# A conditioned hybrid trunk layer on eight cores: where w_ada is used, how weights and x lie in memory, and how wide the xBC filter works

## The edit

- The host stores every weight matrix as blocks `[128, 2048]`, each partition's 8 KB in one run, and x as four tiles `[128, 4096]`, 16 KB in one run per partition. The block sizes and what lands in the ring are the same. yT is stored in the same tiled form.
- `mod`: only blocks 0 to 7 of w_ada (sh1, sc1) come first. The other 16 follow the dt blocks in the list, and scan chunk c uses one of them: 16 matmuls on PE right behind C·B, in the same PSUM bank, and one small DVE addition behind the C·B mask (`modl`). `p_cb` is now raised by these matmuls. The derived values are formed behind the scan. POOL issues one block per chunk.
- x: all four tiles have a buffer of their own, so no load waits for a use.
- u: ACT does channel groups 0 to 2 of each tile, DVE groups 3 to 7 (`u_act`, `u_dve`); ACT's first copy of stage 3 waits for all of u.
- The filter works in 24 units of (group, half of 1024 tokens), with two PSUM banks each and three units in PSUM; the groups 8 to 11 (B and C) come first, their first halves before their second. The last three columns of a first half go to the second half's `pre` by way of POOL (`hist`, `pl_t`, `pl_h`). All samples collect in bank 7 and are filtered once behind the last unit, in 8 DVE operations on 192 columns.

```diff
-        B_ADA = [addblk(w_ada_d, 0, c * 256) for c in range(24)]
-        B_XBC = [addblk(w_in_d, 0, 4096 + c * 256) for c in range(6)]
-        B_DTX = [addblk(wdtx_d, 0, c * 256) for c in range(4)]
+        B_ADA = [addblk(w_ada_d, c) for c in range(8)]
+        B_XBC = {c: addblk(w_in_d, 16 + c) for c in (4, 5, 0, 1, 2, 3)}
+        B_DTX = [addblk(wdtx_d, c) for c in range(4)]
+        B_ADA += [addblk(w_ada_d, c) for c in range(8, 24)]
...
+        UNITS = [(kx, h) for h in range(2) for kx in (8, 9, 10, 11)] + [(kx, h) for kx in range(8) for h in range(2)]
```

On PE, stage 3, and in the scan:

```diff
+            for u, (kx, h) in enumerate(UNITS):
+                b, cc = B_XBC[kx // 2], kx % 2
+                pe.wait_ge(*loaded(b))
+                for i in range(2):
+                    t = 2 * h + i
+                    if u in (0, 4):
+                        pe.wait_ge(u_act, 3 * (t + 1))
+                        pe.wait_ge(u_dve, 5 * (t + 1))
+                    if u >= 3 and i == 0:
+                        pe.wait_ge(tap, 3 * (u - 3) + 3)
+                    last = mm(pe, pb[2 * (u % 3) + i], [(col(b, kk, cc), Uv[:, kk, t * 512:(t + 1) * 512]) for kk in range(8)])
+                last.then_inc(mm_x, 1)
...
-                    last.then_inc(p_cb, 1)
+                    b = B_ADA[8 + c]
+                    pe.wait_ge(*loaded(b))
+                    for cc in range(2):
+                        mm(pe, pb[1][:, 384 + cc * 32:384 + cc * 32 + 17], [(col(b, kk, cc), cTb[:, kk, :]) for kk in range(8)]).then_inc(p_cb, 1)
```

On DVE, u and the filter:

```diff
+            for i in range(4):
+                dve.wait_ge(d_xin[i], 16)
+                for kk in range(3, 8):
+                    ts(Uv[:, kk, i * 512:(i + 1) * 512], xin3[i][:, kk, :], mod[:, 8 + kk, 0:1], mod[:, kk, 0:1], op0=ALU.mult, op1=ALU.add).then_inc(u_dve, 1)
...
+            for u, (kx, h) in enumerate(UNITS):
...
+                dve.wait_ge(c0_ok, u + 1)
+                if u >= 2:
+                    dve.wait_ge(silu, u - 1)
+                stt(c1, prb[:, 1:1025], w(1), c0).then_inc(tap, 1)
+                dve.wait_ge(tap, 3 * u + 1)
+                stt(c0, prb[:, 2:1026], w(2), c1).then_inc(tap, 1)
+                dve.wait_ge(tap, 3 * u + 2)
+                stt(c1, PS[:, (u % 3) * 1024:(u % 3 + 1) * 1024], w(3), c0).then_inc(tap, 1)
```

On ACT, the filter:

```diff
+            for u, (kx, h) in enumerate(UNITS):
+                act.wait_ge(mm_x, u + 1)
...
+                A(pre[SLOT[u]][:, 3:1027], PS[:, (u % 3) * 1024:(u % 3 + 1) * 1024]).then_inc(pre_ok, 1)
...
+                A(ctmp[u % 2][0], pre[SLOT[u]][:, 0:1024], AF.Identity, scale=vecs[:, V_SCW + kx:V_SCW + kx + 1]).then_inc(c0_ok, 1)
+                if u >= 1:
+                    silu_of(u - 1)
```

On POOL, the loads within the filter, behind it, and within the scan:

```diff
+                if u in (7, 11, 15, 19):
+                    b = B_XBC[4] + 5 + (u - 7) // 4
+                    load_blocks(pool, b, b + 1)
+            load_blocks(pool, B_XBC[4] + 9, B_DTX[3] + 5)
...
+                if c < 15:
+                    b = B_DTX[3] + 5 + c
+                    load_blocks(pool, b, b + 1)
```

More of the change, by code:

```diff
@@ L59, in build_program @@
     sts_d = din("sts", [NS, 16, 64, 128])
[L60 to L65, removed]
+    w_ada_d = din("w_ada", [24, 128, 2048])
+    w_in_d = din("w_in", [22, 128, 2048])
+    w_dt_d = din("w_dt", [128, 128])
+    wdtx_d = din("wdtx", [4, 128, 2048])
+    w_out_d = din("w_out", [8, 128, 2048])
+    w_up_d = din("w_up", [16, 128, 2048])
+    w_down_d = din("w_down", [16, 128, 2048])
     vecs_d = din("vecs", [128, NV])
     cst_d = din("consts", [128, NC_])
-    yT_d = dout("yT", [1024, T])
+    yT_d = dout("yT", [4, 128, 4096])
     ysT_d = dout("ysT", [1024, NS])
@@ L269, in load_blocks @@
                     pool.wait_ge(*used_up[b - NSLOT])
-                pool.dma_start(out=wslot(b)[:, :, :], in_=blocks[b]).then_inc(d_w[b % NSLOT], 16)
+                pool.dma_start(out=wslot(b)[:].rearrange("p k c -> p (k c)"), in_=blocks[b]).then_inc(d_w[b % NSLOT], 16)
         def pe_program(pe):
             pe.wait_ge(c_act, 1)
-            for c in range(48):
+            for c in range(16):
                 b, cc = B_ADA[c // 2], c % 2
@@ new lines, in dve_program @@
+            dve.wait_ge(d_stsc, 16)
+            wk = lambda k: bc(vecs[:, V_SCW + k * 12:V_SCW + (k + 1) * 12].unsqueeze(2), [128, 12, NS])
+            tt(cs_a, stsc[:, :, :, 0], wk(0), ALU.mult).then_inc(cs_ok, 1)
+            for k in range(1, 4):
+                if k == 3:
+                    dve.wait_ge(xsc, 1)
+                if k > 1:
+                    dve.wait_ge(cs_ok, 2 * k - 1)
+                tt(cs_b, stsc[:, :, :, k] if k < 3 else nscs_sb[:, :, :, 2], wk(k), ALU.mult).then_inc(cs_ok, 1)
+                dve.wait_ge(cs_ok, 2 * k)
+                tt(cs_a, cs_a, cs_b, ALU.add).then_inc(cs_ok, 1)
@@ L1288, with tiles @@
     wdtx = np.ascontiguousarray(np.repeat(w_in[:, 5632:5648], 64, axis=1))
+    def tiles(w, n):
+        c = w.shape[1] // n
+        return np.ascontiguousarray(w[:, :c * n].reshape(8, 128, c, n).transpose(2, 1, 0, 3)).reshape(c, 128, 8 * n)
+    w_ada_t, w_in_t, wdtx_t, w_up_t = tiles(w_ada, 256), tiles(w_in[:, :5632], 256), tiles(wdtx, 256), tiles(w_up, 256)
+    w_dt_t = np.ascontiguousarray(w_in[:, 5632:5648].reshape(8, 128, 16).transpose(1, 0, 2)).reshape(128, 128)
+    w_out_t = np.concatenate([tiles(w_out[h * 1024:(h + 1) * 1024], 256) for h in range(2)], axis=0)
+    w_down_t = np.concatenate([tiles(w_down[h * 1024:(h + 1) * 1024], 256) for h in range(4)], axis=0)
     in_maps = []
@@ L1295 @@
         in_maps.append({
-            "xT": np.ascontiguousarray(x_prompt[b].T),
+            "x": tiles(x_prompt[b].T, 512),
             "xsT": np.ascontiguousarray(x_sample[js, 0, :].T),
@@ L1301 @@
             "sts": np.ascontiguousarray(state_ssm[0, js]),
-            "w_ada": w_ada, "w_in": w_in, "wdtx": wdtx, "w_out": w_out, "w_up": w_up, "w_down": w_down,
+            "w_ada": w_ada_t, "w_in": w_in_t, "w_dt": w_dt_t, "wdtx": wdtx_t, "w_out": w_out_t, "w_up": w_up_t, "w_down": w_down_t,
             "vecs": vecs, "consts": consts,
@@ L1308 @@
     R = res.results
-    y_prompt = np.stack([R[b]["yT"].T for b in range(8)]).astype(np.float32)
+    y_prompt = np.stack([R[b]["yT"].reshape(4, 128, 8, 512).transpose(0, 3, 2, 1).reshape(T, 1024) for b in range(8)]).astype(np.float32)
     y_sample = np.concatenate([R[b]["ysT"].T for b in range(8)], axis=0)[:, None, :].astype(np.float32)
```

244 lines of the change are left out of this document (108 added, 136 removed).

## What the kernel has to compute

```python
mod = c @ w_ada + b_ada                       # w_ada: 1024 x 6144
sh1, sc1, g1, sh2, sc2, g2 = split(mod, 6)
u = x * (1 + sc1) + sh1
gb, gc, hv, z, xbc, dt_raw = split(u @ w_in)  # 1024 x 5648
y_conv = group_rms_norm(gb * causal_dwconv(gc * hv, conv_w))          # 3 taps
xs, bm, cm = split(silu(causal_dwconv(xbc, ssm_conv_w) + ssm_conv_b)) # 4 taps, 1536 channels
y = ssd_chunked(xs, softplus(dt_raw + dt_bias), a, bm, cm)            # chunks of 128 tokens
y_ssm = group_rms_norm((y + D * xs) * silu(z))
m = concat(y_conv, y_ssm) @ w_out
x = layer_norm(alpha * x + (1 + g1) * m)
v = x * (1 + sc2) + sh2
x = layer_norm(alpha * x + (1 + g2) * (relu(v @ w_up) ** 2 @ w_down))
```

## Where the time went without the edit

| | |
|---|---|
| time, median of 2 runs | 1904.97 us (1904.17 to 1905.76) |
| span of the profiled execution, slowest core | 1904.4 us (cores 1890.5 to 1904.4) |
| busy: PE, DVE, ACT, POOL | 65%, 45%, 32%, 17% of the span |
| DMA | 93.22 MB written, 121.15 MB read from memory |

### One profiled run, no edit

How to read it: one execution, slowest core, us unless ns; L and a number is a source line. 1 busy time by engine, 2 the same in 40 slices (tenths; PEclk the granted TensorE clock), 3 DMA queues, 4 the chain that set the end, 5 groups by cost and what they waited for, 6 DMA issues and landing times.

```text
span 1904.4 us, 22983 instructions; the slowest of 8 cores (1890.5 to 1904.4 us)
## 1 busy us (share of the span) xinstructions
PE 1245.9 (65%) x7250; PEld 647.4 (34%) x7360; DVE 862.2 (45%) x1380; ACT 617.0 (32%) x1131; POOL 322.1 (17%) x327
## 2 busy tenths in 40 slices
PE   0116762555445544422488776998689999999994
PEld 0112221434334333200133332444334444444443
DVE  0005775444444434366545444245234444444476
ACT  0027664343333433300144343155240210302354
POOL 1210001312122122122100000033120000000044
PEclk9998886777777777655599998998899999999997
DMA  9991115000000000255702222401405232232122
GB/s 191 143 189 19 23 23 74 12 1 1 1 1 1 1 1 1 56 130 123 111 1 34 34 34 32 149 1 34 55 1 67 34 45 34 35 43 34 14 77 101
DMA packets 146533, 93.22 MB, mean 49 GB/s; under 512 B 7280, under 2 KB 134512, under 8 KB 146416
## 3 DMA queue, kind: packets, MB, share of 16 engines
q0 software_dynamic: 94640, 47.22, 21.0%
q1 hardware_dynamic: 34880, 36.14, 6.5%
q10 hardware_dynamic: 16896, 8.39, 1.9%
HBM read 121.15 MB, written 17.82 MB: 73 GB/s over the span
## 4 chain that ended last, share of the span: by engine, by line
PE 43%; DVE 18%; issue 13%; ACT 11%; DMA 9%; POOL 4%; DVEq 1%; ACTq 1%; POOLq 0%; another core or an unknown queue 0%; SPq 0%
PE pb L42 38%; DVE s_R L753 10%; ACT s_R L509 10%; DVE s_R L761 7%; DMA s_wr<-w_ada 6%; PE pb L382 4%; POOL s_R L1145 1%; POOL s_R L1136 1%; ACT s_U L509 1%; DMA s_wr<-w_in 1%; DMA s_R<-xT 1%; PE pb L372 1%; DMA s_wr<-w_up 1%; POOL s_U L1173 1%; DVE s_R L757 1%
## 5 line engine op out<-in xcount | busy, mean ns | idle before, releaser
L42 PE MATMUL pb<-s_R,s_wr 128*128 128x512 bf16 (+2 forms) x2969 | 534.2, 336 | 28.3 <-DMA s_wr<-w_up 14.0
L42 PE MATMUL pb<-s_U,s_wr 128*128 128x512 bf16 (+1 forms) x1481 | 294.7, 351 | 105.3 <-DVE s_R L761 37.6
L42 PEld LDWEIGHTS pb<-s_R,s_wr 128*128 128x128 bf16 x3024 | 255.2, 98 | 305.5 <-issue 36.9
L753 DVE TENSOR_TENSOR s_R<-pb,s_R 128x512 f32<-128x512 f32 (+3 forms) x256 | 187.4, 753 | 281.4 <-ACT s_R L509 149.2
L509 ACT ACTIVATE s_R<-pb 128x512 f32<-128x512 f32 (+4 forms) x278 | 163.7, 596 | 371.0 <-PE pb L382 151.8
L42 PEld LDWEIGHTS pb<-s_U,s_wr 128*128 128x128 bf16 x1504 | 126.9, 102 | 254.8 <-issue 144.3
L761 DVE SCALAR_TENSOR_TENSOR s_R<-s_R,s_vecs 128x512 f32<-128x512 f32 (+2 forms) x208 | 147.6, 710 | 140.3 <-ACT s_R L509 131.2
L761 DVE SCALAR_TENSOR_TENSOR s_R<-pb,s_mod,s_R 128x512 f32<-128x512 f32 (+1 forms) x168 | 120.9, 723 | 176.6 <-PE pb L42 161.5
L509 ACT ACTIVATE s_U<-pb 128x512 f32<-128x512 f32 (+1 forms) x160 | 78.3, 511 | 322.3 <-PE pb L42 318.4
L509 ACT ACTIVATE s_R<-s_R 128x512 f32<-128x512 f32 (+7 forms) x205 | 125.3, 611 | 170.9 <-DVE s_R L753 160.4
L42 PE MATMUL pb<-s_R,s_cst 128*128 128x512 f32 (+3 forms) x212 | 100.7, 622 | 119.7 <-DVE s_R L757 98.2
(11 more groups left out here) (108 smaller groups left out, 940.1 us busy)
## 6 DMA issues: line engine op xcount, KB each, us to landing
s_R<-xT SPq DMA_DIRECT2D x7, 2048.0 KB, 21.2
s_wr<-w_ada POOLq DMA_DIRECT2D x24, 512.0 KB, 18.1
s_wr<-w_in POOLq DMA_DIRECT2D x18, 512.0 KB, 11.3
s_R<-sts SPq DMA_DIRECT2D x32, 256.0 KB, 4.0
nss<-s_R ACTq DMA_DIRECT2D x32, 256.0 KB, 3.6
s_wr<-w_up POOLq DMA_DIRECT2D x16, 512.0 KB, 6.0
s_wr<-w_down POOLq DMA_DIRECT2D x16, 512.0 KB, 5.4
yT<-s_R SPq DMA_DIRECT2D x3, 2048.0 KB, 7.0
```

The source lines that it names most:

```text
L42: last = pe.matmul(out, lhsT=l, rhs=m, start=(i == 0), stop=(i == len(pairs) - 1))
L753: return dve.tensor_tensor(out=out, in0=in0, in1=in1, op=op)
```

## Forecast, written ahead of the run

Memory waits bound the start; no engine is full in the filter, and the scan is a chain through four engines. Terms -83.1 - 55.7 + 1 + 5 - 7 - 4 = -143.8 from 1904.4 gave 1761 us, range 1738 to 1790.

## On the chip

Faster: a run takes 6.7% less time than it did.

| | before | after |
|---|---|---|
| median, us | 1904.97 | 1777.0 (1774.65 and 1779.35) |
| ratio | | 0.933, 95% interval 0.930 to 0.936 |
| span of the profiled execution, slowest core | 1904.4 | 1777.4 |

Timed again, three executions of the changed kernel gave 1773.6, 1773.6 and 1777.9 (0.931, interval 0.929 to 0.933). The forecast was 1761 with 1738 to 1790 around it: 1777 is inside, 16 us above the point.

A forecast was written before the change was run, and what follows sets the result against it.

The forecast's parts named there:

- Part 1, start: Start up to ACT's first filter copy: 19.8 MB at 330 GB/s, copy at 72.9 instead of 155.96 us, -83.1.
- x is there by then, as it had the larger share of the rate: Start: x, at 190 or more of some 300 GB/s read, has landed when u is computed, so no wait.
- Rival E: Start: with w_ada getting the larger share, mod is ready at 45, x last at 62; -8, 1753 us; chance 0.09.
- Part 2, filter: Filter: 24 units of 1024 tokens at 4.0 us, bound by DVE, 98.5 us instead of 154.2, -55.7.
- rival B: Filter: PE at 1.2 GHz becomes the bound, 7.0 to 7.4 us a unit; +72 or more, 1833 us; chance 0.06.
- Part 3, dt: Between filter and scan: the last dt block is issued late with a w_ada block right behind; +1, between 0 and 4.
- Part 4, scan: Scan: moved w_ada matmuls cost 0.3 us per chunk, +5 in all, bounds 0 and 1.0 a chunk.
- Rival C: Scan: moved matmuls paid in full, 1.0 us per chunk and more at the first; +11, 1772 us; chance 0.12.
- Part 5, later loads: Convolution and MLP: longer runs shorten waits for w_in, -7 (-2 to -10), and w_up, -4 (-1 to -8).
- Rival A: Start and later loads: long runs give nothing, start at 276 GB/s, +12, later gains shrink by 8; 1781 us; chance 0.14.
- main case: Whole kernel: every term as forecast, long runs at 330 GB/s in the start; 1761 us, chance 0.57.
- Rival D: Weight loads: a contiguous block is spread over few of 16 DMA engines; 2320 us at 29 us a block; chance 0.02.

The follow-up runs named there:

- second profile: The changed kernel run again unchanged and profiled: 1773.6 us, ratio 0.931.
- cT and loads: Changed kernel with cT and xs in one run per partition, and the first w_up blocks and last dt block issued earlier: 1754.6 and 1755.3 us.
- cT alone: Changed kernel with cT and xs stored in one run per partition, loads issued as before: 1766.2 us, ratio 0.925.
- x first: Changed kernel with the four x tiles issued right behind cT, ahead of xs and the state tables, small runs kept: 1772.3 us, ratio 0.929.
- filter begun on half of u: Changed kernel with contiguous cT and xs, first four filter units not waiting for all of u, x tiles 3 and 4 issued later: 1765.7 us.
- all together: Changed kernel with contiguous cT and xs, filter started on the first half of u, w_up and last dt block issued earlier: 1755.1 us, ratio 0.920.

## Afterwards

### Why the prediction was right, and where it was not

- **Part 1, start.** The bytes were right: the eighth block is used at 62.4 us on average over the cores (forecast 62), DVE's u operations took 9.24 / 20 = 0.46 (0.47), and where x is in time the first copy comes at 73.3 (72.9). The step that failed is "x is there by then, as it had the larger share of the rate". That share was read from a kernel whose weights had short runs. With long ones x is asked for some 9 us later and comes late on several cores, and on one core w_ada itself was 10 us late. So eight cores no longer start alike: +9 us on the one that ends last in the second profile. The forecast's own sign of being wrong, a start later than 80 us, came true on core 4 of the first profile (83.1) and on cores 0 and 3 of the second (82.2 and 80.3). Rival E had named x as last, as an 8 us gain with `mod` ready at 45; its place was right, its sign and the 45 (62 measured) were not.
- **Part 2, filter.** Unit 3.96 us (4.0), 98.7 us (98.5), and undone it costs 55.4 (55.7). PE stayed at 0.98 of its clock; rival B fell.
- **Part 3, dt.** Mis-sized: with its +1 the forecast had 116.9 us from first copy to scan, and the two profiles of the changed kernel have 116.4 to 121.4. Waits for the last dt block make up to 1.3 us of it. The larger part was not in the forecast: PE stops on four of eight cores at the same place, the 24th matmul with `wdt`, without a semaphore to wait for (before, one core had such a stop, 3.78 us). Core 7:

```profile
174.63 0.76 PE L42 MATMUL PS<-s_wdt,s_U 128*128 128x16 bf16 x23
177.13 2.97 PE L42 MATMUL PS<-s_wdt,s_U 128*128 128x16 bf16 x105 [1.75 <-issue]
```

  PE stands there for its own instructions. They come over the DMA engines too, in packets of mostly 16 KB, on a queue of their own (profile page of core 7: packets, MB, share of the engines' time):

```profile
q8 instruction: 62, 1.02, 0.2%
```

  In the 14 profiles with their 112 cores the stop occurs 53 times: 52 times at PE's 1469th instruction, and once, before, at its 1981st, 512 later. In matmuls with `wdt` that is the 24th, with u on ACT alone the 26th, with the old filter the 17th, before the 11th. Each time PE goes on 0.9 to 1.6 us after a 16 KB packet of that queue has ended (core 7: ended at 175.82, on at 177.13). On the cores of the changed kernel that don't stop, this packet began 12 us or more ahead of the dt matmuls. So the code came late; why it did on some cores and not on others is open. Weight loads are queued in this stretch, and with the last dt block issued earlier the stop was shorter (with cT and loads 0.4 to 2.0 us, with cT alone 1.8 to 3.9), but no run tests this.
- **Part 4, scan.** Forecast +5, measured nothing (470.5 and 469.5 on average, 469.7 before). The slack of 0.41 us was too low a reading: another 0.5 per chunk on top of the 0.58 still costs 0.15 at most. Rival C fell.
- **Part 5, later loads.** Mis-sized: -7 and -4 forecast. On average over the cores the convolution gained 1 us and the stretch to w_up 2. PE's waits for w_in did go, from 10.0 us to at most 0.5, but the step "go" = "gain" failed: before, cores 0 and 4 waited 8.7 and 7.1 us for w_in and their convolution took 383.1 and 384.0 us, and the five cores that didn't wait took 382.6 to 384.7. PE idles some 150 us of this stage for other engines, so the waits for w_in were mostly covered. For w_up, the 14.02 us were those of core 2, the slowest of before; the other seven waited 8.0 to 13.9, and on average the wait went from 10.5 to 8.1.
- **Rival A** (long runs give nothing, 1781) was nearer in time than the main case, as was C (1772), and wrong in mechanism: undone they cost 10 us. The forecast's own ground against it, 288 against 313 GB/s, compared loads with a cast to loads without one; the run with short runs is the test. The rule of the Trainium skill that 512 bytes is enough for line rate (DMA: Bandwidth & Descriptors, Specifications) did not hold for these loads: with runs of 1 and 2 KB the eighth block is used at 75.3 us on average, with long ones at 61.8. Rival D fell: a w_up block lands in a median 5.2 us on core 1 (before 5.8).
- **Luck.** That the time is inside the range is in part cancelling: on core 0 of the second profile the start is 9.3 and the filter with dt 3.3 too long, the scan 4.6 too short, the samples and convolution 4.1 too long.

### What to carry to other kernels

On eight cores a sum made on one core's trace lacks a term: the time is that of the slowest, and an edit that makes cores unequal costs more than the mean shows. Read the joints on all cores, before and after. Before a wait is counted as a gain, see whether the cores without it are any faster. When large transfers get longer runs, look at what small ones share the DMA engines with them, and store these in one run per partition too. And a wait that follows an issue behind other work on its queue (w_up here) can be worth more than a faster transfer: here 9.6 us against some 2.

### What was not expected of the hardware

cT's landing went from 9 to 22 us through nothing but longer runs in another queue. PE can stand for up to 4.5 us at a fixed place of its code, because the next 16 KB of instructions come late.

The matmul clock of cores 6 and 7 stood at 0.82 for 95 us in the first profile, while cores 4 and 5 of the same die did 402 and 414 matmuls at 1.00. In five later profiles (cT and xs, x first, filter begun on half of u, both, all together) the granted clock was at 0.81 too, for 4 to 25 us in all, each time on both cores of a pair (0 and 1, 2 and 3, 4 and 5, 6 and 7) for about the same time; in four of the five one pair of a die had it and the other did not. The Trainium skill describes a limiter that takes a whole die to 13/16 (TensorE: Matmul & The Clock Gate, Seeing it yourself); the level fits, the whole die does not, and the measurement decides.
